# Alternating the first loads and moving the memory's load and squares in a hybrid encoder layer

**Profile.** How to read it: one execution, slowest core, us unless ns; L and a number is a source line. 1 busy time by engine, 2 the same in 40 slices (tenths; PEclk the granted TensorE clock), 3 DMA queues, 4 the chain that set the end, 5 groups by cost and what they waited for, 6 DMA issues and landing times.

```text
span 933.0 us, 11996 instructions; the slowest of 8 cores (928.9 to 933.0 us)
## 1 busy us (share of the span) xinstructions
PE 809.2 (87%) x5022; PEld 504.2 (54%) x5022; DVE 328.0 (35%) x563; ACT 265.2 (28%) x441; POOL 58.5 (6%) x85
## 2 busy tenths in 40 slices
PE   5988899999999999999999888999976666666666
PEld 4657699888888788776776454333321111111111
DVE  4555877656745555735374412000000000000000
ACT  6655556645634345423333201100000000000000
POOL 2300100000020010101000200000000000000000
PEclk9997999999999999999999869888999999999999
DMA  9933567677633332331329999999999999999997
GB/s 278 303 93 92 147 210 212 209 249 222 222 92 102 113 103 83 113 116 56 124 82 319 340 348 323 334 346 345 332 345 348 344 333 341 348 345 332 342 345 263
DMA packets 41958, 223.76 MB, mean 240 GB/s; under 512 B 5627, under 2 KB 6011, under 8 KB 22833
## 3 DMA queue, kind: packets, MB, share of 16 engines
q1 hardware_dynamic: 38480, 218.65, 70.6%
q10 hardware_dynamic: 3425, 4.36, 1.8%
HBM read 222.42 MB, written 0.56 MB: 239 GB/s over the span
## 4 chain that ended last, share of the span: by engine, by line
PE 59%; DMA 30%; DVE 7%; ACT 2%; issue 1%; SPq 1%; ACTq 0%; DVEq 0%
DMA w_raw<-in_w_down 14%; PE psum L638 13%; PE psum L625 11%; PE psum L627 9%; PE psum L626 9%; DMA w_raw<-in_w_gate_up 6%; DMA big_raw<-in_w_gate_up 4%; DMA out_raw<-in_w_gate_up 4%; DMA w_raw<-in_w_proj 2%; PE psum L915 2%; PE psum L899 2%; PE psum L644 1%; PE psum L643 1%; PE psum L937 1%; DVE w_lo L1387 1%
## 5 line engine op out<-in xcount | busy, mean ns | idle before, releaser
L625 PE MATMUL psum<-x_hl,w_hi 128*128 128x512 f32 x384 | 161.1, 419 | 13.4 <-DVE x_hl L1393 9.5
L626 PE MATMUL psum<-x_hl,w_hi 128*128 128x512 f32 x384 | 152.6, 397 | 0.0
L1061 ACT ACTIVATE w_hi<-w_raw 128x1024 fp32r<-128x1024 f32 (+1 forms) x128 | 117.9, 921 | 100.6 <-PE psum L644 45.9
L1387 DVE TENSOR_TENSOR w_lo<-w_raw,w_hi 128x1024 fp32r<-128x1024 f32 x88 | 107.8, 1226 | 57.6 <-ACT w_hi L1061 57.2
L1706 DVE TENSOR_TENSOR act_prod<-psum,work 128x256 f32<-128x256 f32 x11 | 4.7, 424 | 318.2 <-ACT work L1367 318.2
L625 PEld LDWEIGHTS psum<-x_hl,w_hi 128*128 128x128 f32 x384 | 73.8, 192 | 33.4 <-issue 15.1
L627 PE MATMUL psum<-x_hl,w_lo 128*128 128x512 f32 x224 | 90.1, 402 | 0.0
L1362 ACT ACTIVATE work<-psum,small 128x512 f32<-128x512 f32 x11 | 7.6, 687 | 262.1 <-PE psum L638 262.1
L626 PEld LDWEIGHTS psum<-x_hl,w_hi 128*128 128x128 f32 x384 | 73.9, 192 | 11.7
L638 PE MATMUL psum<-big_raw,work 128*64 128x512 f32 x232 | 57.6, 628 | 22.4 <-DMA big_raw<-in_w_gate_up 22.4
L627 PE MATMUL psum<-x_hl,w_hi 128*128 128x512 f32 x160 | 62.6, 391 | 0.0
(11 more groups left out here) (312 smaller groups left out, 1122.2 us busy)
## 6 DMA issues: line engine op xcount, KB each, us to landing
w_raw<-in_w_proj SPq DMA_DIRECT2D x108, 512.0 KB, 4.3
big_raw<-in_w_gate_up SPq DMA_DIRECT2D x29, 1024.0 KB, 33.1
big_raw<-in_w_down SPq DMA_DIRECT2D x19, 1024.0 KB, 32.2
tokens<-in_w_gate_up SPq DMA_DIRECT2D x17, 1024.0 KB, 32.2
split_raw<-in_w_gate_up SPq DMA_DIRECT2D x12, 1024.0 KB, 31.1
extra_raw<-in_w_gate_up SPq DMA_DIRECT2D x10, 1024.0 KB, 32.0
big_raw<-in_w_out SPq DMA_DIRECT2D x8, 1024.0 KB, 14.5
w_raw<-in_w_gate_up SPq DMA_DIRECT2D x8, 1024.0 KB, 32.5
```

The costliest lines, as they stand in the source:

```text
L625: mm(dst, ahi, bhi, start=first, stop=False)
L626: mm(dst, ahi, blo, start=False, stop=False)
L1061: fn(split_slots(u)[0], raw_unit(u), ACT.Copy).then_inc(hi_done, 1)
L1387: tt(lo, raw_unit(u), hi.bitcast(F32), ALU.subtract).then_inc(lo_done, 1)
```

**Timings so far.**

- median of the runs shown: 941.98 us (941.03 to 942.31, 3 runs)
- the profiled execution, its own time: 934.79 us
- its span on the slowest core (core 2): 933.0 us
- spans of the eight cores: 928.9 to 933.0 us
- TensorE matmuls, busy: 809.2 us, 87% of the span
- VectorE / ScalarE, busy: 328.0 us (35%) / 265.2 us (28%)
- DMA: 223.76 MB, 240 GB/s over the span

**Reference program.**

```python
u = rms_norm(h, norm_mix[l])
p = u @ w_in[l]
fq, fk, fv, ff, gqkv, gz, ga, gb, mq = jnp.split(p, SPLITS, axis=-1)
o_fox = forgetting_attention(fq, fk, fv, log_f)      # 6 heads
o_gdn = gated_deltanet(gqkv, gz, ga, gb, ...)        # 6 heads
mkv = rms_norm(mem, mem_norm[l]) @ w_mem_kv[l]
mk, mv = jnp.split(mkv, 2, axis=-1)
o_mem = memory_attention(mq, mk, mv)                 # 4 heads
h = h + jnp.concatenate([o_fox, o_gdn, o_mem], axis=-1) @ w_out[l]
gate, up = jnp.split(rms_norm(h, norm_ffn[l]) @ w_gate_up[l], 2, axis=-1)
h = h + (jax.nn.silu(gate) * up) @ w_down[l]
```

**Change tried.** The first loads go w0, x0, w1, x1, w2, x2, w3, x3, x4, w4, x5, w5, x6, w6, x7, w7. The memory's array is laid out as four pieces of 0.5 MB; two are loaded after w9, one after w10, one after w11, on a semaphore of their own. ScalarE squares a quarter of the memory directly ahead of that quarter's split, and the splits come at visits 18, 20, 22 and 24. TensorE sums the squares at visit 27, the root follows at visit 29. The gate sums move from visit 22 to 23 on TensorE and to 24 on VectorE, the gates' exponentials from 22 to 24 on ScalarE. Nothing else changes.

```diff
@@ -115,9 +115,9 @@
 
 GATES_DELAY = 6
 
-MEM_SQ_AT = VPG + 1
-MEM_SUMS_AT = VPG + 5
-MEM_AT = {VPG + 6: 0, VPG + 8: 1, VPG + 10: 2, VPG + 12: 3}
+MEM_AT = {VPG + 2: 0, VPG + 4: 1, VPG + 6: 2, VPG + 8: 3}
+MEM_SUMS_AT = VPG + 11
+MEM_ROOT_AT = VPG + 13
 
 OUT = [(i, hf) for heads in (range(KD - 2), range(KD - 2, KD)) for hf in range(2) for i in heads]
 
@@ -596,13 +596,17 @@
             def load_x(j):
                 sp.dma_start(res_t[:, 1024 * j:1024 * j + 1024], x_t[j]).then_inc(sem(f"x_in{j}"), 16)
 
-            X_AT = {0: (0, 1), 1: (2,), 2: (3, 4), 3: (5, 6), 4: (7,)}
+            def load_mem(j):
+                sp.dma_start(extra_raw[:, 1024 * j:1024 * j + 1024], mem_t[j]).then_inc(sem("mem_in"), 16)
+
+            X_AT = {0: (0,), 1: (1,), 2: (2,), 3: (3, 4), 4: (5,), 5: (6,), 6: (7,)}
+            MEM_LOAD_AT = {UPG + 1: (0, 1), UPG + 2: (2,), UPG + 3: (3,)}
             for b in range(N_PROJ):
                 load(b)
                 for j in X_AT.get(b, ()):
                     load_x(j)
-                if b == UPG - 1:
-                    sp.dma_start(extra_raw[:, :], mem_t).then_inc(sem(f"x_in{UPG - 1}"), 16)
+                for j in MEM_LOAD_AT.get(b, ()):
+                    load_mem(j)
                 if b in EARLY_AT:
                     load(N_PROJ + EARLY_AT.index(b))
             for b in range(N_PROJ + len(EARLY_PLACES), len(BLOCKS)):
@@ -980,11 +984,11 @@
                 if t == MEM_SUMS_AT:
                     pe.wait_ge(sem("raw_squared"), UPG + 4)
                     squares_by_quarter(mem_parts, mem_sq, MEM_LEN)
-                if t == MEM_SUMS_AT + 1:
+                if t == MEM_ROOT_AT:
                     memory_sums()
                 if t == VPG + 5:
                     gates_turn()
-                if t == VPG + 6:
+                if t == VPG + 7:
                     gate_sums()
                 for n, kind, h, v in head_visit(t):
                     {"mem": mem_side, "gdn": gdn_side, "fox": fox_side}[kind](n, h, v)
@@ -1097,7 +1101,7 @@
 
             def mem_square(j):
                 if j == 0:
-                    act.wait_ge(sem(f"x_in{UPG - 1}"), 32)
+                    act.wait_ge(sem("mem_in"), 64)
                 fn(mem_sq[j], extra_raw[:, 1024 * j:1024 * j + 1024], ACT.Square).then_inc(sem("raw_squared"), 1)
 
             def memory_parts():
@@ -1109,6 +1113,7 @@
                 inv_root(mem_root, mem_sums, 1.0 / (32 * D_MODEL)).then_inc(sem("norm_roots"), 1)
 
             def mem_split(j):
+                mem_square(j)
                 for k in range(4 * j, 4 * j + 4):
                     fn(um_hi[:, k, :], mem_raw[:, k, :], ACT.Copy, scale=A["mem_norm"][:, k:k + 1]).then_inc(sem("input_hi"), 1)
 
@@ -1309,11 +1314,9 @@
                     fn(wg[:, :, 0:NG], gate_w, ACT.Copy).then_inc(sem("gate_w_hi"), 1)
                 if t == VPG - 1:
                     input_roots()
-                if MEM_SQ_AT <= t < MEM_SQ_AT + 4:
-                    mem_square(t - MEM_SQ_AT)
                 if t == MEM_SUMS_AT:
                     memory_parts()
-                if t == MEM_SUMS_AT + 1:
+                if t == MEM_ROOT_AT:
                     memory_roots()
                 if t == VPG:
 
@@ -1330,7 +1333,7 @@
 
                     act.wait_ge(sem("rows_summed"), 1)
                     act.dma_start(gate_rows[0:NG, :], rows).then_inc(sem("rows_stored"), 16)
-                if t == VPG + 6:
+                if t == VPG + 8:
                     gate_factors()
                 if at_end == VPG - 1 and g < N_OWN:
                     own_copy(g)
@@ -1822,7 +1826,7 @@
     a["par"] = np.ascontiguousarray(np.concatenate([parts[n] for n in PAR], 1))
     tokens, mem = a.pop("x"), a.pop("mem")
 
-    a["mem_t"] = np.ascontiguousarray(mem.T.reshape(KD, P, MEM_LEN).transpose(1, 0, 2).reshape(P, -1))
+    a["mem_t"] = np.ascontiguousarray(mem.T.reshape(4, 4, P, MEM_LEN).transpose(0, 2, 1, 3).reshape(4, P, SLOT))
 
     w, kv = a.pop("w_in"), a.pop("w_mem_kv")
     blocks = []
```

**Effect.** The edit saved 0.99% of the run time.

The changed kernel takes **0.9901 of the time before**, with a 95% interval of 0.9882 to 0.9920. The kernel before took 941.64 us beside it (median; 941.03 to 942.31), so by the ratio the change is worth 9.3 us and the changed kernel stands at 932.3 (its runs: 931.71, 931.84 and 933.46); 933.0 was predicted.

What follows compares the result with a forecast made beforehand. TensorE, busy nearly throughout, bounds the kernel until a DMA-rate weight stream takes over. Core 1's gains of 3.2 and 5.6 us leave it slowest at 924.0, a span fall of 9.0: median 942.0 to 933.0, range 929.5 to 938.

Steps and rivals of the forecast that it cites:

- a microsecond ahead of group 2 is a microsecond at the end: TensorE before group 2 (first memory head): time taken off there comes off the end, since later distances stay nearly unchanged.
- the stream: 1 MB weight blocks at the DMA's rate to the end: keeps its length, 447.9 us on core 1, 444.5 on core 2.
- the sum: Whole kernel: core 2 gains 13.6 us, core 1 3.2 and 5.6; core 1 becomes the slower, span falls by 9.0.
- The first part: First loads reordered, weight blocks land earlier: squares of x start 4.9 us earlier on core 2, 3.2 on core 1.
- The second part: Memory's load, squares, root and gate sums moved: 8.7 us less on core 2 and 5.6 on core 1 before group 2.
- the new wait: TensorE at unit 11 waits 1.9 us for VectorE's low half, behind the first memory split; taken without low clock.
- the last wait: TensorE ahead of group 2, behind the root's chain at visit 29: 0.8 us of the 2.1 us wait stays.
- rival 1: Wait at unit 11 lowers the clock 1.4 to 3 us, whole 2.1 before group 2 stays: gain 4 to 6; chance 0.16.
- Rival 2: Tail: the end is set by what all cores draw together, so an earlier start only slows it: 942; chance 0.05.
- Rival 3: Group 0: short gaps at unit after unit keep TensorE at 1.2 GHz, making the kernel slower, some 946; chance 0.06.

Runs made afterwards that it cites:

- an added 7.1 us: Changed kernel with 64 extra matmuls ahead of group 2's first one, result overwritten: ratio to the kernel before 0.9973, against 0.9898 without them.
- the second chip of the experiments: Changed kernel, unaltered, run against the kernel before on another chip, beside its two parts: ratio 0.9899 (0.9885 to 0.9914).
- the first part alone: Kernel before with only the order of the first weight and input loads changed, memory still one load: ratio 0.9972 (0.9960 to 0.9983).
- the part was timed at 6.9 alone: Changed kernel with the first loads back in the old order, memory changes kept: ratio to the kernel before 0.9926 (0.9914 to 0.9939).

**Why the prediction was right.**

**What carries.** The argument that a microsecond ahead of group 2 is a microsecond at the end holds in the main: 386.7 to 386.9 us from group 2 to the stream on 23 of the 24 cores in the three profiles of the changed kernel (389.1 on the other), an added 7.1 us that came out as 7.0, and an unchanged stream. One microsecond of it was read as fixed and is not. On cores 0, 1 and 5 of the kernel before, the clock fell behind the wait of 1.9 us ahead of group 2, and from there to the stream they took 387.7 to 387.8 us, the others 386.7. Behind the 0.66 us of the changed kernel it stayed up on core 1. The windows behind the start of group 2 there, kernel before, then the changed kernel:

```profile
97.00:102.00 5.00, 4.86 (x28) 4.89 (x29) 3.53 (x6) 2.22 (x6) 0.00 (x0) 0.66 0.63 195
```

```profile
88.00:93.00 5.00, 4.26 (x34) 4.16 (x35) 3.70 (x6) 4.02 (x9) 0.37 (x1) 1.00 0.63 217
```

So core 1 gains 8.75 us up to group 2 and another 1.06 behind it, which makes the 9.8 at the stream; the sum, which was made on this core, put that second term at nothing.

**The first part** was put at 4.9 us on core 2 and 3.2 on core 1, from squares at 38.6 and 38.9. Core 1 has 38.87. Core 2 has 39.99, 1.4 late, and its row of 11.00 us shows why: its first matmul was at 9.54 before. Its first weight block was split at 6.36 us, where it was 4.60 before. In each profile of either kernel this first block is split at 4.4 to 5.2 us on four of the cores and at 6.0 to 6.9 on the other four, always one early and one late in each pair of neighbours (0 and 1, 2 and 3, 4 and 5, 6 and 7), and not always the same one (two profiles of before, three of the changed kernel). On the second chip of the experiments core 2 got it at 4.66, and the squares of x then started as forecast:

```profile
9.74 0.77 PE L629 MATMUL psum<-x_hl,w_hi 128*128 128x512 f32 x1 [9.74 <-DVE x_hl L1396]
...
35.26 0.40 PE L629 MATMUL psum<-x_hl,w_hi 128*128 128x512 f32 x1
...
38.56 2.78 PE L675 MATMUL psum<-work,cst 128*32 128x512 f32 x24
```

Unit 7 starts there at 35.26 (35.4 forecast). On average over the eight cores the squares start at 39.5 instead of 42.7, 3.1 us earlier; the first part alone was timed at 2.6. The 4.9 was one core's figure; that core's squares had started last before, though its first block had come early.

**The second part** was put at 36.4 us from visit 16 to group 2. Core 1 has 36.5, with the terms 2.01 for the new wait (1.9 forecast), 1.86 for the gate sums (1.97), 1.94 for the memory's squares (1.94) and 0.66 for the last wait (0.8). On average over the cores the distance falls from 43.2 to 37.1, by 6.1 us, and the part was timed at 6.9 alone; the spell of low clock behind group 2's wait, which it also ends, makes up 0.35 of the difference on average (387.09 to 386.74 from group 2 to the stream). Loading the memory later costs nothing, as costed. On core 2 the pieces landed 8.1 to 9.9 us after their issues, the last of those at 36.8, so by 47, and ScalarE first reads them at 60.96. The Trainium skill (DMA: Bandwidth & Descriptors, Anatomy of one DMA) gives the fit for one transfer, issued by GpSimd, from which the prediction estimated 3.2 us for a piece. With 14 us to spare, that price would have changed nothing here.

**The main mis-sized step** is the price of the new wait. The prediction took 1.9 us without low clock, because core 1's squares had run at the full clock after a wait of 2.10, and left the low clock to rival 1 with 1.4 to 3 us. In the changed kernel the clock fell behind that 2.0 us wait on 3, 6 and 7 of the eight cores in three profiles, 16 of 24. The rows of core 2 show it at work: the matmuls start 0.23 us apart until 67.06 and then 0.43, until 70.26; it costs 1.5 us (38.0 against 36.5). So rival 1's mechanism is there at its lower price on most cores, and only its other half, a last wait of 2.1 us, is not. Core 2 shows the two misses together: group 2 was to start near 88 us on both cores, core 1 has 88.39 and core 2 91.05, late by 1.4 us of first block and 1.6 of low clock; its 13.6 us came out as 10.7.

That the sum came out even so has some luck in it. On average the changed kernel needs 37.1 us from visit 16 to group 2 where 36.4 were forecast. But the kernel before had needed 43.2 on average, and the sum was made on core 1 with 42.0, one of the cores that the low clock had hurt least up to there. 0.7 us of gain too much and 1.2 too little largely cancel. The core ends fell by 8.9 and 9.3 us, the span's forecast fall was 9.0.

**The rivals.** Rival 2 falls by the two unchanged streams. Rival 3 asked for a clock below full in group 0; in the changed kernel's profile it is 1.00 in every window of 5 us from 15 to 40 us on all eight cores, with at most one wait for weights there on a core, of up to 0.9 us (core 5). The Trainium skill (TensorE: Matmul & The Clock Gate, A second HAM failure mode), which the prediction set beside this rival, tells of frequent short idles between groups of matmuls that swing the clock. Such idles did not come in group 0, so this run does not try that rule; what brought the clock down was the single wait of 2.0 us, on some cores.

**What to carry to other kernels.**

A wait on TensorE for another engine is often a question of what stands ahead in that engine's order: with VectorE's 1.6 us of memory tiles ahead of it TensorE waited 2.0 us in one place and 2.6 in the next, and 0.4 where the tiles stood behind the low half and the copy that it was waiting for. Before moving a block of work to an earlier visit, list what it is put in front of, on each engine, and move the producer halves separately if their consumers differ. And compare stages by their distances within one run: in the changed kernel the one from group 2 to the stream repeated within 0.2 us on 23 of 24 cores, while the stream behind it was 6 us longer in one of its three profiles than in the other two.

**What the runs showed of the hardware.**

The granted clock after one and the same wait (2.01 to 2.05 us in the changed kernel's profile, at unit 11 on all eight cores) fell on three cores and not on the other five. On core 2 it fell 1.3 us after the wait had ended (at 67.06, the wait ended at 65.78) and stayed down for some 3.3 us. In the kernel before it fell behind a wait of 1.93 us on core 1 (0.66 from 97 to 102 us) and not behind one of 2.12 us on core 2, both ahead of group 2. What separates the cores stays open. The first weight block is split either near 4.7 or near 6.4 us, one core of each pair of neighbours early and the other late in all fourteen profiles, and the squares of x are 0.8 us later where it is late (on average 39.96 against 39.12 in the changed kernel's profile). Why the pairs split so is not shown. The stream's rate differed by 1.5% between profiles with all sixteen DMA engines busy (336 and 341 to 342 GB/s on core 1).
